# The last stage of a hybrid decoder step: eight of nine residual tiles are turned by DRAM blocks and VectorE instead of by TensorE

## The chip, the cores and the metric

The kernel runs on one core of one Trainium2 chip. The metric is device time in microseconds (us), the median of several runs. A profile of one execution comes beside it: it shows every instruction of every engine with its start, its duration and what released it.

## What is computed

One step of a one-layer decoder over 1024 prompt rows (plus 16 meta rows) and 32 sample rows, D = 1024. Only the end matters here:

```python
h = h + concat([y_a, y_b]) @ w_out
u = relu(rmsnorm(h, norm_ffn) @ w_up)          # FFN_HIDDEN = 4096
h = h + (u * u) @ w_down
y = rmsnorm(h, norm_final)                      # y_prompt (1024 x 1024), y_sample (32 x 1024)
```

All arrays are float32. The kernel splits each factor of a product into a high and a low fp32r part, and a product is high*high + high*low + low*high: three matmuls of 128x512 per 128 rows of the contraction.

## The kernel before

**Layout.** `hT` holds h transposed: feature on the partition, token along the row, eight groups of 128 features (`KT`), 32 sample tokens and 1024 prompt tokens. Tokens come in nine tiles: tile 0 is the 32 sample tokens (`NS`), tiles 1 to 8 are 128 prompt tokens each.

**The down product.** The contraction over 4096 hidden features runs in blocks. Blocks 0 to 3 (`BLOCKS`, 3584 features) go through a scheme of seven products for each pair of feature groups (`D_SEQ`, units of 12 matmuls in blocks 1 to 3); VectorE adds each unit from its PSUM bank into `hT` (`down_rows`, L3453). In the last block, products 5 and 6 are each followed by a `change_basis` add over `hT` (L3439). When product 5 has been added for all four pairs, the left half of h (tiles 1 to 4, and tile 0) is final and `fin_w` becomes 1; after product 6 the right half (tiles 5 to 8) is final and `fin_w` becomes 2.

**The last stage.** The last 512 hidden features (`LAST_PAIRS`) are multiplied the other way round: token on the partition, features along the row, so that the result is y's own layout. For each tile `last_down` runs two units (`half` 0 and 1), each of 12 matmuls of 128x512 (L2555, L2556, L2560) into one PSUM bank. The bank must hold that tile of h in the same layout beforehand: `seed_h` puts it there with eight TensorE transposes of 128x128 (L2540), the identity being the other operand. `SEEDS` says ahead of which tile's products which tiles are seeded: (1, 2) ahead of tile 1, (0, 3) ahead of tile 3, (4, 5), (6, 7), and (8) alone. Tile 0 has no products in this stage; its bank is free again once VectorE has read it (`fin_y`).

**After the products.** ScalarE squares each finished half and sums it (`square_half`, L1852). VectorE adds the two sums (`mean_square`, L3581 and L3582), GpSimd takes the power -1/2 (L1333), VectorE scales both halves of the tile from PSUM into one of five `y_tok` buffers (`scale_y`, L3589), SyncE (SP) stores it (L1043; L1040 for tile 0). The order of tiles is `FINAL` = 1, 2, 0, 3, ..., 8. Tile 8 has its own end, `weigh_last`. 

**Banks.** PSUM has eight banks in four pairs. Units of blocks 1 to 3 rotate over the even banks; tile t of the last stage takes both banks of one pair, in the same rotation. So tile t + 4 reuses the banks of tile t.

**Queues.** Each engine runs its instructions in order and waits at semaphores. SP issues nearly all transfers. Nothing is on SP's queue between the load of `norm_final` and the first store of y.

**A pattern that is already in the kernel.** In the middle of the kernel `slice_x` loads x in blocks of 32 tokens by 32 features (L772, 128 KB each, in runs of 128 bytes), and VectorE turns every 32x32 block with one instruction (`turn_slice`, L3222). The values kept for the attention part go to DRAM in the same way (`spill_blocks`, L780).

Of the kernel before, what the change touches and what calls it, by code (L numbers as in the profile page):

```python
# [10 lines left out]
F32 = mybir.dt.float32  # L11
F32R = mybir.dt.float32r

P = 128
# [64 lines left out]
def kept_cols(t):  # L79

    return (0, NS) if t == 0 else (NS + (t - 1) * P, P)
# [30 lines left out]
def build(nc, x_prompt, x_sample, state_conv_a, state_conv_qkv, state_ssm, meta_tokens, norm_mix, w_in,  # L112
# [4 lines left out]
    with ctx:  # L117
# [14 lines left out]
        def place(name, shape, dt, offset):  # L132
            return nc.alloc_sbuf_tensor_at(name, shape, dt, offset=offset)
# [147 lines left out]
        def scratch(name, shape):  # L281
            return nc.dram_tensor(name, shape, F32, kind="Internal").ap()
# [3 lines left out]
        At_d, X_d, Y_d = [scratch(n, [(NT - 1) * NH * P // SOLVED, BP]) for n in ("At_kept", "X_kept", "Y_kept")]  # L286
        At0_d, Y0_d = [scratch(n, [NB0, BP0]) for n in ("At0_kept", "Y0_kept")]
        o_d = scratch("o_kept_blocks", [SEQ, NH * P])
        D_d = scratch("decay_kept", [NT - 1, P, NH * P])
        k_d, v_d = [scratch(n, [SEQ, NH * P]) for n in ("k_kept_blocks", "v_kept_blocks")]  # L290
        gate_d = scratch("gate_kept_rows", [NH, P, TOK])
# [46 lines left out]
        yt = [place(f"y_tok{i}", [P, D], F32, R1 + 4096 * (1 + i)) for i in range(NY)]  # L338
        assert 4096 * (1 + NY) <= 2 * OPB
        y_last = yt[NT % NY]  # L340
        y_sq = [place(f"y_squares{i}", [P, 512], F32, RK + 2048 * i) for i in range(NSQ)]
        assert 2048 * NSQ <= 2 * OPB

# [92 lines left out]
        LAST_SET = len(U_SETS) + len(D_SEQ)  # L436

        FINAL = (1, 2, 0, 3, 4, 5, 6, 7, 8)
        SEEDS = {1: (1, 2), 3: (0, 3), 4: (4, 5), 6: (6, 7), 8: (8,)}

        def last_unit(q):
            return LAST0 + q

        def unit_tables():
            pairs, reads = [], []
            for u, (c, x) in enumerate(U_SEQ):
                pairs.append(FIRST_BANKS[u] if u < len(FIRST_BANKS) else CHAIN_BANK[x])
                reads.append(2 if (c, x) == (1, 2) else 1)
            for b, x, pair in D_SEQ:
                reads.append(len(SINGLE_READS[x]) if b else 1)  # L450
                pairs.append((pairs[-1] + 1) % 4 if b else CHAIN_BANK[x])
            banks = [(2 * i,) for i in pairs]
            for q in range(2 * (NT - 1)):
                banks.append((2 * ((pairs[-1] + 1 + q // 2) % 4) + q % 2,))
                reads.append(1)
            return banks, [READ0 + sum(reads[:u + 1]) for u in range(len(reads))]
# [31 lines left out]
        def set_made(s):  # L488
            return N_MIX + s + 1
# [68 lines left out]
        def scaled(m):  # L558
            return 2 + m + 1
# [14 lines left out]
        def op_loads(o):  # L574

            return FIRST_LOADS[2 + o % 2] + 16 * (o // 2 + 1)
# [95 lines left out]
        def hrow(f):  # L672

            return (f + 4) % KT
# [52 lines left out]
        def _(sp):  # L727
# [1138 lines left out]
        def _(pe):  # L1866
# [647 lines left out]
            def down(b, x, pair):  # L2514
                u, s = D_UNIT[b, x, pair], D_SET[b, x, pair]
                high, low = down_set(b, set_h, s), down_set(b, set_l, s)
                if b == 0:
                    if pair == 0:
                        pe.wait_ge(low_s, FIRST_LOW + x + 1)
                    product(u, s, high, low, op0_h[x], op0_l[x], x >= 4)  # L2520
                else:
                    o = NP * (b - 1) + x
                    if pair == 0:
# [3 lines left out]
            def seed_h(t):  # L2527

                o, c = kept_cols(t)
                pe.wait_ge(smp_dve, scaled(COUPLES))  # L2530
                if t == 0:
                    pe.wait_ge(acc_read_dve, read(LAST0 - 1))
                else:
                    pe.wait_ge(fin_w, 1 if t <= (NT - 1) // 2 else 2)
                    for half in range(2):
                        pe.wait_ge(acc_read_dve, banks_read_before(last_unit(2 * (t - 1) + half)))
                    if t == 4:
                        pe.wait_ge(fin_y, 1)
                for k in range(KT):
                    ins = pe.matmul(final_bank(t, k // 4)[0:c, P * (k % 4):P * (k % 4) + P], hT[:, hrow(k), o:o + c], eye,  # L2540
                                    start=(k % 4 == 0), stop=(t == 0 and k % 4 == 3), is_transpose=True)
                if t == 0:
                    ins.then_inc(fin_turned, 1)

            def last_down(i):

                cols = slice(P * i, P * i + P)
                for half in range(2):
                    u = last_unit(2 * i + half)
                    if u == LAST0:  # L2550
                        pe.wait_ge(u_scaled, 2 * UP_PAIRS + LT)
                    if i == 0:
                        pe.wait_ge(w_high, set_made(LAST_SET + 2 * half + 1))
                    for k in range(LT):
                        pe.matmul(unit_bank(u), u_h[:, k, cols], wx_h[half][:, k, :], start=False, stop=False)  # L2555
                        pe.matmul(unit_bank(u), u_l[:, k, cols], wx_h[half][:, k, :], start=False, stop=False)  # L2556
                    if i == 0:
                        pe.wait_ge(w_low, set_made(LAST_SET + 2 * half + 1))
                    for k in range(LT):
                        ins = pe.matmul(unit_bank(u), u_h[:, k, cols], wx_l[half][:, k, :], start=False, stop=(k == LT - 1))  # L2560
                    ins.then_inc(acc_done, 1)

            for i in range(len(WHOLE)):
# [16 lines left out]
            for b, x, pair in D_SEQ:  # L2580
                down(b, x, pair)
                if (b, x, pair) == (0, 0, 0):
                    sample_down_rest(0)
                if (b, x, pair) == (0, NP - 1, PAIRS - 1):
                    sample_down_half(1)
                if b and (x, pair) == (1, 0):
                    sample_down_rest(b)
                if 1 <= b < len(BLOCKS) - 1 and (x, pair) == (NP - 1, 1):
                    sample_down_half(b + 1)
                if b == len(BLOCKS) - 1 and (x, pair) == (2, 0):  # L2590
                    sample_down_last()
# [9 lines left out]
        def _(dve):  # L2601
# [990 lines left out]
            def weigh_last():  # L3592
# [12 lines left out]
                dve.tensor_scalar(y_last[:, ACT_LAST:D], y_last[:, ACT_LAST:D], rx[:, t:t + 1], None,  # L3605
                                  ALU.mult).then_inc(fin_y, 1)

            dve.wait_ge(s_norm, 48)
# [33 lines left out]
```

## Time and the profile before

| | |
|---|---|
| median of 3 runs | 1227.67 us (1226.44 to 1227.85) |
| the profiled execution, its own time | 1225.72 us |
| its span, first to last instruction | 1223.9 us |
| TensorE busy | 1211.6 us, 99% of the span |
| VectorE busy | 799.4 us, 65% |
| ScalarE busy | 462.9 us, 38% |
| GpSimd busy | 646.4 us, 53% |
| DMA, mean over the span | 130 GB/s |

"Busy" of an engine is the time in which it ran an instruction; PE is TensorE's matmuls, PEld its weight loads, DVE is VectorE, ACT ScalarE, POOL GpSimd, SP SyncE, and a q behind a name is that engine's issue of transfers. PEclk is the granted TensorE clock, 1.00 being 2.4 GHz. Matmuls overlap in the pipeline, so the duration of one (389 ns) is longer than the distance between two (227 ns).

### The profile page before, as it was taken

To read this page: it belongs to the slowest core of one execution; us is meant where nothing else is said; L and a number is where in the kernel's file an instruction comes from. 1 tells how busy PE (TensorE), PEld (TensorE's weight loads), DVE (VectorE), ACT (ScalarE), POOL (GpSimd) and SP (SyncE) were. 2 spreads that over 40 slices of the span, in tenths; PEclk is the share of its full clock that TensorE was granted. 3 is DMA by queue.
4 is the path that set the end of the run, shared out by engine and by line. 5 is a ranking of instruction groups with operands and counts; after the bars stand their busy time and mean duration, and the time that the engine had idled before them with its cause. 6 is when DMAs were issued, how large, how long until landed. Compare 5 with 4: busy or idle time off the path is not lost.

```text
span 1223.9 us, 20135 instructions
## 1 busy us (share of the span) xinstructions
PE 1211.6 (99%) x7704; PEld 1064.4 (87%) x7704; DVE 799.4 (65%) x1275; ACT 462.9 (38%) x810; POOL 646.4 (53%) x501
## 2 busy tenths in 40 slices
PE   8999999999999999999999999999999999999998
PEld 7899999899999999998788888888787878877886
DVE  5556899546676766547896766555667657556742
ACT  6556654321222223235333333323434443333412
POOL 3333110112222112125988889787789989887720
PEclk9999999999999999999999999999999999999999
DMA  7163674853635444521254535343745452542012
GB/s 227 47 122 95 175 195 84 224 153 102 166 82 143 113 92 96 109 81 35 78 184 142 163 116 171 134 151 129 271 120 203 172 168 74 206 137 70 18 57 86
DMA packets 236034, 158.83 MB, mean 130 GB/s; under 512 B 103431, under 2 KB 209187, under 8 KB 233250
## 3 DMA queue, kind: packets, MB, share of 16 engines
q1 hardware_dynamic: 214738, 142.39, 39.7%
q10 hardware_dynamic: 21200, 15.14, 4.3%
q8 instruction: 62, 1.02, 0.3%
q14 instruction: 34, 0.28, 0.1%
HBM read 107.18 MB, written 50.33 MB: 129 GB/s over the span
## 4 chain that ended last, share of the span: by engine, by line
PE 95%; DVE 2%; issue 1%; POOL 1%; ACT 0%; DMA 0%; POOLq 0%; SPq 0%; DVEq 0%; ACTq 0%
PE banks L2427 16%; PE banks L2429 15%; PE banks L2430 15%; PE banks L1873 11%; PE banks L1875 11%; PE banks L1874 11%; PE banks L2458 1%; PE banks L2444 1%; PE banks L2555 1%; PE banks L2556 1%; PE banks L2560 1%; PE banks L2103 1%; PE banks L2096 1%; PE banks L1948 1%; PE banks L2129 1%
## 5 line engine op out<-in xcount | busy, mean ns | idle before, releaser
L1873 PE MATMUL banks<-xn_high,w_high 128*128 128x384 f32 (+1 forms) x656 | 220.5, 336 | 0.3 <-DVE xn_low L2634 0.3
L1875 PE MATMUL banks<-xn_high,w_low 128*128 128x384 f32 (+1 forms) x656 | 213.3, 325 | 0.0
L1874 PE MATMUL banks<-xn_low,w_high 128*128 128x384 f32 (+1 forms) x656 | 213.1, 325 | 0.0
L1074 POOL TENSOR_TENSOR w_low<-w_raw,w_high 128x1024 fp32r<-128x1024 f32 x30 | 77.0, 2568 | 216.4 <-ACT w_high L1346 216.4
L3453 DVE TENSOR_TENSOR hT<-hT,banks 128x512 f32<-128x512 f32 x148 | 98.3, 684 | 97.6 <-PE banks L2430 96.4
L2427 PE MATMUL banks<-op_high,set_high 128*128 128x512 f32 x336 | 131.6, 392 | 0.0
L2429 PE MATMUL banks<-op_low,set_high 128*128 128x512 f32 x336 | 130.8, 389 | 0.0
L2430 PE MATMUL banks<-op_high,set_low 128*128 128x512 f32 x336 | 130.7, 389 | 0.0
L1873 PEld LDWEIGHTS banks<-xn_high,w_high 128*128 128x128 f32 x656 | 123.2, 188 | 4.6 <-issue 1.2
L1874 PEld LDWEIGHTS banks<-xn_low,w_high 128*128 128x128 f32 x656 | 123.5, 188 | 0.0
L1875 PEld LDWEIGHTS banks<-xn_high,w_low 128*128 128x128 f32 x656 | 123.2, 188 | 0.0
L1224 POOL TENSOR_TENSOR set_low<-w_up_sum,set_high 128x512 fp32r<-128x512 f32 x58 | 96.6, 1670 | 29.7 <-ACT set_high L1684 29.7
L2427 PE MATMUL banks<-up_high_T,set_high 128*128 128x512 f32 x248 | 97.7, 394 | 0.9 <-POOL set_low L1224 0.9
L2430 PE MATMUL banks<-up_high_T,set_low 128*128 128x512 f32 x248 | 96.6, 390 | 0.0
L2429 PE MATMUL banks<-up_low_T,set_high 128*128 128x512 f32 x248 | 96.6, 389 | 0.0
L1224 POOL TENSOR_TENSOR set_low<-w_up_raw,set_high 128x512 fp32r<-128x512 f32 x49 | 75.6, 1544 | 30.2 <-ACT set_high L1684 30.2
L2427 PE MATMUL banks<-up_high_B,set_high 128*128 128x512 f32 x204 | 79.9, 392 | 0.0
L2429 PE MATMUL banks<-up_low_B,set_high 128*128 128x512 f32 x204 | 79.4, 389 | 0.0
L2430 PE MATMUL banks<-up_high_B,set_low 128*128 128x512 f32 x204 | 79.4, 389 | 0.0
L1684 ACT ACTIVATE set_high<-w_up_sum 128x512 fp32r<-128x512 f32 x58 | 36.6, 632 | 111.2 <-PE banks L2430 84.3
L2427 PEld LDWEIGHTS banks<-op_high,set_high 128*128 128x128 f32 x336 | 63.1, 188 | 15.1 <-issue 2.2
L1298 POOL TENSOR_TENSOR set_low<-w_down,set_high 128x512 fp32r<-128x512 f32 x36 | 66.4, 1851 | 17.6 <-ACT set_high L1793 17.6
(432 smaller groups left out, 2768.1 us busy)
## 6 DMA issues: line engine op xcount, KB each, us to landing
op_raw<-ops_kept SPq DMA_DIRECT2D x21, 1024.0 KB, 5.0
w_up_raw<-in_w_up SPq DMA_DIRECT2D x16, 1024.0 KB, 6.5
w_raw<-in_w_in SPq DMA_DIRECT2D x28, 512.0 KB, 5.0
ops_kept<-u_rows SPq DMA_DIRECT2D x28, 512.0 KB, 2.7
ops_kept<-u_T SPq DMA_DIRECT2D x42, 256.0 KB, 2.3
w_down_half<-in_w_down SPq DMA_DIRECT2D x3, 2048.0 KB, 8.3
w_down<-in_w_down SPq DMA_DIRECT2D x24, 256.0 KB, 4.1
w_raw<-in_w_out SPq DMA_DIRECT2D x8, 512.0 KB, 4.6
```

What stands on the lines that cost most here:

```text
L1074: pool.tensor_tensor(w_l[n % 2][:, :, :], w_raw[n % 2][:, :, :], w_h[n % 2][:, :, :].bitcast(F32), ALU.subtract).then_inc(w_low, 1)
L1224: pool.tensor_tensor(set_l[s % 4][:, :, :], up_source_at(s), set_h[s % 4][:, :, :].bitcast(F32), ALU.subtract).then_inc(w_low, 1)
L1298: pool.tensor_tensor(down_set(b, set_l, s), down_source(b, pair, PRODUCTS[x][0]), down_set(b, set_h, s).bitcast(F32), ALU.subtract).then_i ...
L1684: act.activation(set_h[s % 4][:, :, :], up_source(c, name), ACT.Copy).then_inc(w_high, 1)
L1873: pe.matmul(bank[:, 0:w], w_h[n % 2][:, k, :], hi[:, c0:c0 + w], start=(k == first), stop=False)
L1874: pe.matmul(bank[:, 0:w], w_h[n % 2][:, k, :], lo[:, c0:c0 + w], start=False, stop=False)
L1875: ins = pe.matmul(bank[:, 0:w], w_l[n % 2][:, k, :], hi[:, c0:c0 + w], start=False, stop=(k == last))
L1948: ins = pe.matmul(in_bank(n, 0)[:, 0:w], weights[:, k, :], part[:, k, 0:w], start=start, stop=stop)
L2427: pe.matmul(bank, high[:, j, :], op_high[:, j, :], start=(j == 0 and not begun), stop=False, skip_group_check=True)
L2429: pe.matmul(bank, high[:, j, :], op_low[:, j, :], start=False, stop=False, skip_group_check=True)
L2430: ins = pe.matmul(bank, low[:, j, :], op_high[:, j, :], start=False, stop=(j == n - 1), skip_group_check=True)
L3453: dve.tensor_tensor(hc, hc, both, ALU.add if sign > 0 else ALU.subtract).then_inc(acc_read_dve, 1)
```

## The change

Only tile 1 is still seeded by TensorE. For the others SP writes the columns of `hT` to a scratch tensor `h_d` in DRAM (`send_h`) and reads them back (`load_h`) so that each 32x32 block lies in SBUF with its feature on the partition; VectorE then transposes all blocks of a half at once, straight into the accumulator bank (`turn_h`). Tile 0 is turned into `y_tok` buffer 0 and needs no bank. The buffers lie where operands of the last products and a part of w_down were. `UNIT_BANKS` puts the last four units of block 3 in the odd banks, and `last_down` waits for the turned tile.

```diff
+        h_d = scratch("h_kept_rows", [D, KEPT])
...
-        SEEDS = {1: (1, 2), 3: (0, 3), 4: (4, 5), 6: (6, 7), 8: (8,)}
+        SLICES = [16 * (P // QUAD) * n for n in (5, 4)]
...
-            banks = [(2 * i,) for i in pairs]
+            banks = [(2 * i + (u >= len(pairs) - PAIRS),) for u, i in enumerate(pairs)]
...
-            return unit_bank(last_unit(2 * (t - 1) + half) if t else last_unit(2 * 3 + half))
+            return unit_bank(last_unit(2 * (t - 1) + half)) if t else yt[0][:, 512 * half:512 * half + 512]
...
+            quads = {2: 4, 3: 9, 4: 9, 0: 9, 5: 12, 6: 12, 7: 17, 8: 17}[t]
+            return (op_load[0], op_loads(20) + 16 * quads) if t in (2, 5, 6) else (op_load[1], op_loads(19) + 16 * quads)
...
+            def send_h(c0, n, sent):
+                sp.dma_start(h_d.rearrange("(k p) c -> p k c", p=P)[:, :, c0:c0 + n], hT[:, :, c0:c0 + n]).then_inc(sent, 16)
+
+            def load_h(t, load):
+
+                o, c = kept_cols(t)
+                for i in range(c // QUAD):
+                    cols = slice(o + QUAD * i, o + QUAD * i + QUAD)
+                    sp.dma_start(h_tile(t)[QUAD * i:QUAD * i + QUAD, :].rearrange("r (k c) -> r k c", c=QUAD),
+                                 h_d[:, cols].rearrange("(k r) c -> r k c", r=QUAD)).then_inc(load, 16)
+
+            sp.wait_ge(fin_w, 1)
+            send_h(NS + P, P, x_slice[0])
+            send_h(NS + 2 * P, 2 * P, x_slice[1])
+            send_h(0, NS, x_slice[1])
+            sp.wait_ge(x_slice[0], SLICES[0] + 16)
+            sp.wait_ge(w_low, set_made(D_SET[len(BLOCKS) - 1, 5, PAIRS - 1]))
+            load_h(2, op_load[0])
+            sp.wait_ge(x_slice[1], SLICES[1] + 32)
+            load_h(3, op_load[1])
+            load_h(4, op_load[1])
+            load_h(0, op_load[1])
+            sp.wait_ge(fin_w, 2)
+            send_h(NS + 4 * P, 2 * P, x_slice[0])
+            send_h(NS + 6 * P, 2 * P, x_slice[1])
+            sp.wait_ge(acc_done, done(LAST0 - 1))
+            sp.wait_ge(x_slice[0], SLICES[0] + 32)
+            load_h(5, op_load[0])
+            load_h(6, op_load[0])
+            sp.wait_ge(x_slice[1], SLICES[1] + 48)
+            load_h(7, op_load[1])
+            load_h(8, op_load[1])
             for t in FINAL[:-1]:
...
-                pe.wait_ge(smp_dve, scaled(COUPLES))
-                if t == 0:
-                    pe.wait_ge(acc_read_dve, read(LAST0 - 1))
-                else:
-                    pe.wait_ge(fin_w, 1 if t <= (NT - 1) // 2 else 2)
...
+                if i:
+                    pe.wait_ge(x_slice_t, h_turned(i + 1))
...
+            seed_h()
             for t in range(1, NT):
-                for seeded in SEEDS.get(t, ()):
-                    seed_h(seeded)
                 last_down(t - 1)
...
+            def turn_h(t):
+
+                dve.wait_ge(*h_loaded(t))
+                for half in range(2):
+                    dve.wait_ge(acc_read_dve, banks_read_before(last_unit(2 * (t - 1) + half)))
+                for half in range(2):
+                    ins = dve.transpose(final_bank(t, half), h_tile(t)[:, 512 * (1 - half):512 * (2 - half)])
+                ins.then_inc(x_slice_t, 1)
...
+            turn_h(2)
+            turn_h(3)
+            turn_h(4)
+            turn_few()
             dve.wait_ge(s_norm, 48)
             for t in FINAL[:-1]:
                 mean_square(t)
                 if t:
                     scale_y(t, 0).then_inc(acc_read_dve, 1)
                     scale_y(t, 1).then_inc(acc_read_dve, 1)
+                    if t + 4 < NT:
+                        turn_h(t + 4)
```

`turn_few` is the same for tile 0: two transposes of 32x512 into `y_tok`. Each `load_h` of a prompt tile is four transfers ("quads") of 128 KB, tile 0 is one quad. `h_loaded` makes tiles 3, 4 and 0 wait for all nine of their quads together, tiles 5 and 6 for their eight, tiles 7 and 8 for their eight.

## Rows read from the trace of the kernel before

**Rows 1.** The page: busy time of TensorE, and its granted clock in 40 slices

```profile
PE 1211.6 (99%) x7704; PEld 1064.4 (87%) x7704; DVE 799.4 (65%) x1275; ACT 462.9 (38%) x810; POOL 646.4 (53%) x501
...
PEclk9999999999999999999999999999999999999999
```

**Rows 2.** Busy time in stretches of the last stage; last: clock, DMA share, GB/s

```profile
1166.80:1178.60 11.80, 11.80 (x62) 10.07 (x61) 4.68 (x7) 2.06 (x6) 3.04 (x2) 1.00 0.04 17
1178.60:1189.50 10.90, 10.90 (x66) 9.35 (x66) 4.64 (x12) 3.31 (x10) 1.66 (x3) 1.00 0.26 94
1189.50:1211.20 21.70, 21.70 (x106) 18.20 (x105) 5.57 (x13) 4.82 (x14) 1.65 (x3) 1.00 0.21 85
```

**Rows 3.** The chain that ended last, by time: start us, length us, what

```profile
1166.86 1.75 PE banks L2540 x16
1168.60 0.23 PE banks L2555
...
1173.15 0.91 PE banks L2560 x4
...
1179.50 1.75 PE banks L2540 x16
```

**Rows 4.** TensorE's groups from 1150 us on, shapes kept apart

```profile
L2540 PE MATMUL banks<-c_main,hT 128*128 128x128 f32 x64 | 7.8, 273 | 0.0
L2540 PE MATMUL banks<-c_main,hT 128*32 128x128 f32 x8 | 1.0, 272 | 0.0
```

**Rows 5.** VectorE's block transposes: into PSUM, and in SBUF

```profile
L2938 DVE STREAM_TRANSPOSE banks<-v_tile 128x512 f32<-128x512 f32 x8 | 5.8, 726 | 0.2
L3044 DVE STREAM_TRANSPOSE yb_full<-o_blocks 128x512 f32<-128x512 f32 x7 | 5.0, 710 | 0.2
```

**Rows 6.** VectorE in order of time: start us, length us, what, idle before

```profile
1156.79 1.84 DVE L3439 TENSOR_TENSOR hT<-hT 128x512 f32<-128x512 f32 x1
...
1167.81 2.02 DVE L3439 TENSOR_TENSOR hT<-hT 128x512 f32<-128x512 f32 x1
1174.89 0.16 DVE L3581 TENSOR_TENSOR ssx<-sso 128x1 f32<-128x1 f32 x1 [5.06 <-ACT y_squares L1852]
1175.08 0.15 DVE L3582 TENSOR_SCALAR ssx<-ssx 128x1 f32<-128x1 f32 x1
1175.90 1.41 DVE L3589 SCALAR_TENSOR_TENSOR y_tok<-banks,rx,norm_final_b 128x512 f32<-128x512 f32 x2 [0.67 <-POOL rx L1333]
...
1216.37 0.69 DVE L3596 TENSOR_TENSOR y_tok<-banks,norm_final_b 128x512 f32<-128x512 f32 x1 [1.19 <-ACT y_squares L1852]
```

**Rows 7.** SP's queue in order of time: eight block loads; the last stage

```profile
513.43 6.73 SPq L772 DMA_DIRECT2D x_slice<-in_x_prompt  x8
...
1145.12 0.33 SPq L1036 DMA_DIRECT2D norm_final_b<-in_norm_final  x1
1177.34 5.72 SPq L1043 DMA_DIRECT2D out<-y_tok  x2
```

**Rows 8.** DMA, 519 to 522 us (128-byte reads); 188 to 196 us (128-byte writes)

```profile
GB/s 217 219 217 212 209 213 193 200 220 217 219 207 202 189 137 155 201 220 219 212 210 212 217 213 218 218 218 212 212 212 208 184 177 184 217 196 169 74 41 41
DMA packets 4593, 0.58 MB, mean 193 GB/s; under 512 B 4593, under 2 KB 4593, under 8 KB 4593
...
GB/s 0 0 0 0 0 0 0 0 0 0 0 0 0 0 0 0 0 0 0 0 0 50 147 143 131 155 143 146 128 124 81 147 173 172 161 150 149 136 147 148
```

**Rows 9.** The block loads of x: SP's issue, ns shortest/median/longest

```profile
L772 SPq DMA_DIRECT2D x_slice<-in_x_prompt x32: 335/596/1941, 445.9 to 519.6; - x32
```

**Rows 10.** One us of the stores of S_sample, runs of 512 bytes; GB/s last

```profile
249.00:250.00 1.00, 1.00 (x7) 1.00 (x7) 0.10 (x1) 0.00 (x0) 0.00 (x0) 1.00 1.15 348
```

**Rows 11.** Stores of y: KB and us to landing; GB/s from 1177 to 1186 us

```profile
out<-y_tok SPq DMA_DIRECT2D x7, 512.0 KB, 2.6
...
GB/s 0 0 0 0 0 364 400 382 437 419 328 0 0 0 0 0 0 0 0 0 0 0 0 0 0 0 0 0 0 400 419 382 400 419 310 0 0 0 0 255
```

**Rows 12.** GpSimd in order of time: the low parts of the last weights

```profile
1158.04 11.24 POOL L1328 TENSOR_TENSOR w_last_low<-w_last_raw,w_last_high 128x1024 fp32r<-128x1024 f32 x4
```

More of the change, by code:

```diff
@@ L340, in build @@
         y_last = yt[NT % NY]
+        h_late = [place(f"h_blocks_late{i}", [P, 2, D], F32, a)
+                  for i, a in enumerate((R1 + 4096 * (1 + NY), RK + 2048 * NSQ, RK + 2048 * NSQ + 8192))]
+        h_second = place("h_blocks_second", [P, D], F32, R1 + 2 * OPB + 24576)
+        h_few = place("h_blocks_few", [QUAD, D], F32, R1 + 2 * OPB + 24576 + 4096)
+        assert 4096 * (1 + NY) + 8192 <= 2 * OPB and 2048 * NSQ + 16384 <= 2 * OPB
         y_sq = [place(f"y_squares{i}", [P, 512], F32, RK + 2048 * i) for i in range(NSQ)]
@@ L463, in final_bank, with h_turned, h_loaded, h_tile @@
         def final_bank(t, half):
-            return unit_bank(last_unit(2 * (t - 1) + half) if t else last_unit(2 * 3 + half))
+            return unit_bank(last_unit(2 * (t - 1) + half)) if t else yt[0][:, 512 * half:512 * half + 512]
+        def h_turned(t):
+            return N_OUT + t - 1
+        def h_loaded(t):
+            quads = {2: 4, 3: 9, 4: 9, 0: 9, 5: 12, 6: 12, 7: 17, 8: 17}[t]
+            return (op_load[0], op_loads(20) + 16 * quads) if t in (2, 5, 6) else (op_load[1], op_loads(19) + 16 * quads)
+        def h_tile(t):
+            if t in (0, 2):
+                return (h_few if t == 0 else h_second)[:, :]
+            return h_late[(t - 3) // 2][:, (t - 3) % 2, :]
         def done(u):
@@ L2522, in down @@
                     o = NP * (b - 1) + x
+                    if pair == 0 and (b, x) == (len(BLOCKS) - 1, NP - 1):
+                        pe.wait_ge(smp_dve, scaled(COUPLES))
                     if pair == 0:
@@ L2525, in down, with seed_h @@
                     product(u, s, high, low, op_h[op_slot(o)], op_l[op_slot(o)], False)
-            def seed_h(t):
-                o, c = kept_cols(t)
-                pe.wait_ge(smp_dve, scaled(COUPLES))
-                if t == 0:
-                    pe.wait_ge(acc_read_dve, read(LAST0 - 1))
-                else:
-                    pe.wait_ge(fin_w, 1 if t <= (NT - 1) // 2 else 2)
[L2535 to L2538, printed above, removed]
+            def seed_h():
+                o, c = kept_cols(1)
+                pe.wait_ge(fin_w, 1)
+                for half in range(2):
+                    pe.wait_ge(acc_read_dve, banks_read_before(last_unit(half)))
                 for k in range(KT):
[L2540 to L2543, printed above, removed]
+                    pe.matmul(final_bank(1, k // 4)[:, P * (k % 4):P * (k % 4) + P], hT[:, hrow(k), o:o + c], eye,
+                              start=(k % 4 == 0), stop=False, is_transpose=True)
             def last_down(i):
                 cols = slice(P * i, P * i + P)
+                if i:
+                    pe.wait_ge(x_slice_t, h_turned(i + 1))
                 for half in range(2):
@@ L2554, in last_down @@
                     for k in range(LT):
-                        pe.matmul(unit_bank(u), u_h[:, k, cols], wx_h[half][:, k, :], start=False, stop=False)
-                        pe.matmul(unit_bank(u), u_l[:, k, cols], wx_h[half][:, k, :], start=False, stop=False)
+                        pe.matmul(unit_bank(u), u_h[:, k, cols], wx_h[half][:, k, :], start=False, stop=False,
+                                  skip_group_check=i > 0)
+                        pe.matmul(unit_bank(u), u_l[:, k, cols], wx_h[half][:, k, :], start=False, stop=False,
+                                  skip_group_check=i > 0)
                     if i == 0:
@@ L2559, in last_down @@
                     for k in range(LT):
-                        ins = pe.matmul(unit_bank(u), u_h[:, k, cols], wx_l[half][:, k, :], start=False, stop=(k == LT - 1))
+                        ins = pe.matmul(unit_bank(u), u_h[:, k, cols], wx_l[half][:, k, :], start=False, stop=(k == LT - 1),
+                                        skip_group_check=i > 0)
                     ins.then_inc(acc_done, 1)
@@ L3606, in weigh_last, with turn_few @@
                                   ALU.mult).then_inc(fin_y, 1)
+            def turn_h(t):
+                dve.wait_ge(*h_loaded(t))
+                for half in range(2):
+                    dve.wait_ge(acc_read_dve, banks_read_before(last_unit(2 * (t - 1) + half)))
+                for half in range(2):
+                    ins = dve.transpose(final_bank(t, half), h_tile(t)[:, 512 * (1 - half):512 * (2 - half)])
+                ins.then_inc(x_slice_t, 1)
+            def turn_few():
+                dve.wait_ge(*h_loaded(0))
+                for half in range(2):
+                    ins = dve.transpose(final_bank(0, half)[0:NS, :], h_few[:, 512 * (1 - half):512 * (2 - half)])
+                ins.then_inc(fin_turned, 1)
+            turn_h(2)
+            turn_h(3)
+            turn_h(4)
+            turn_few()
             dve.wait_ge(s_norm, 48)
```

## The prediction

> **What bounds the kernel now.** I read the page first. TensorE is busy for 99% of the span and its granted clock is 1.00 (2.4 GHz) in every slice [rows 1]. In the stretches of the last stage it is busy all of the time, VectorE less than half of it, and the DMA engines stand at 4 to 26% of their time [rows 2]. The chain of waits then shows what TensorE does there: the last unit of block 3 ends at 1166.86 us, and from there the chain is seeds and products of the last stage without a gap [rows 3]. Sixteen transposes take 1.75 us, 0.109 us each. A tile's 24 matmuls run from 1168.60 to 1174.06 (the start of the last four, 1173.15, and their 0.91): 5.46 us; the next tile's from there to 1179.50: 5.44 us [rows 3]. The stage is then 72 transposes (64 and 8 in two shapes of the same length [rows 4]), 7.9 us, and 8 x 5.45 = 43.6 us of products: 51.5, which puts its end at 1218.3. The span ends at 1223.9. The 5.6 us between are the norm and the store of tile 8, which the change leaves alone. So each us of transposes that TensorE loses is a us of the end, as long as nothing else is late.
>
> **What is removed.** 72 - 8 = 64 transposes: 64 x 0.109 = 7.0 us, all on the path that sets the end.
>
> **What is added, and when it must be there.** The one transposed tile is ready at 1166.86 + 0.87 = 1167.73. Tile t then starts at 1167.73 + 5.45 (t - 1): tile 2 at 1173.2, 3 at 1178.6, 4 at 1184.1, 5 at 1189.5, 6 at 1195.0, 7 at 1200.4, 8 at 1205.9, end at 1211.3. A tile's turn is two block transposes into PSUM, 2 x 0.726 = 1.45 us [rows 5].
>
> The starting gun is `fin_w` = 1 at 1156.79 + 1.84 = 1158.63, the second at 1167.81 + 2.02 = 1169.83 [rows 6]. SP has nothing on its queue in between [rows 7], and the store that follows (1177.34) has five buffers, so SP may be late by several tiles without being waited for.
>
> *Rates.* A quad is 1024 runs of 128 bytes, as the `x_slice` loads are. Where only such loads ran, 4593 packets went in 3 us: 0.67 us a quad, 193 GB/s [rows 8]. This includes the start of a dip; I take 0.65. SP needs 6.73 us for eight issues in a row, 0.84 each, at a place where a 512 KB weight load was ahead of them in the same queue [rows 7], and 0.60 in the median [rows 9], so the issue does not limit an already full queue. Sends have runs of 512 and 1024 bytes; the nearest row is the store of `S_sample`, in runs of 512 bytes, at 348 GB/s [rows 10]: 1.5 us for 512 KB, 3.0 us for 1 MB. A store of 512 KB in long rows lands 2.6 us after its issue [rows 11]; at the 420 GB/s or so of such a store [rows 11] 1.25 us of it are data, and some 1.3 latency, which I split into 0.9 ahead of the data and 0.4 behind it.
>
> *First half.* Data starts at 1158.7 + 0.9 = 1159.6. Tile 2's columns are through at 1161.1, tiles 3 and 4 at 1164.1, tile 0 (one quad's worth of short runs) at 1164.8. Tile 2's landing frees SP at 1161.5; its four quads lie in the rings behind the other sends, so their data runs from 1164.8 to 1167.4, landing 1167.9. VectorE is busy with the last `change_basis` until 1169.83, turns tile 2 until 1171.3, and TensorE wants it at 1173.2: 1.9 us to spare. SP sees the second landing at about 1165.3 and issues nine quads; data until 1167.4 + 9 x 0.65 = 1173.3, landing 1173.8. Tiles 3, 4 and 0 are turned by 1175.3, 1176.7 and 1178.1; tile 3 is wanted at 1178.6: 3.3 us to spare.
>
> *Second half.* SP has issued the nine at about 1171.5 and sends tiles 5 to 8; 2 MB of data follow the quads, 1173.3 to 1179.3. Tiles 5 and 6 have landed in DRAM at 1176.7, so SP waits little, and their eight quads run behind the last send, 1179.3 to 1184.5, landing 1185.0. Turn of tile 5: 1185.0 to 1186.5, wanted at 1189.5: 3.0 us to spare. Quads of tiles 7 and 8 until 1189.7, landing 1190.2.
>
> *VectorE.* One tile of norm costs it 0.35 + 0.67 of waiting for GpSimd + 1.41 = 2.45 us [rows 6]. It norms tile 1 from 1178.1 to 1180.6 (now 1174.89), waits for tile 5, and then works without a gap: norm 2, turn 6 until 1190.4 (wanted 1195.0); norms 0 and 3, turn 7 until 1196.7 (wanted 1200.4); norm 4, turn 8 until 1200.6 (wanted 1205.9); norms 5, 6 and 7, the last when ScalarE has squared tile 7 (products end 1205.9): until 1209.3. `weigh_last` needs half 0 of tile 8, done at 1208.6 and squared 0.8 later, 1209.4. So the tail is not moved. Seven turns of 1.45 and 1.4 for tile 0 (in SBUF, 0.71 each [rows 5]) add 11.6 us of VectorE work in a stage where it idled for more than half of 44 us [rows 2].
>
> The other edits cost nothing. Odd banks for the last four units of block 3: the same banks pairwise, read by the same adds, and the odd banks' earlier users (the sample rows) are long done. ScalarE's squares of tile 0 wait for `turn_few`, 1178.1, before tile 2's banks are even wanted back. GpSimd's low parts, 1158.04 to 1169.28 [rows 12], are wanted by the second unit's last four matmuls, now at 1167.73 + 4.5 = 1172.3: 3.0 us of cover instead of 3.9; if that cover were gone, each us late would be one of the end. The stores of y start some 10 us later, at about 1186 to 1188, behind the last quads; the first buffer is wanted again by the norm of tile 5 at 1200.6, and tile 0's store, the one it waits for, is issued at about 1193 and lands 2 us later.
>
> **Sum.** -7.0 + 0 of stalls. Profiled span 1223.9 - 7.0 = 1216.9; own time 1225.7 - 7.0 = 1218.7. The median of the runs shown is 2.0 us above the profiled run's time; from the median it is 1227.67 - 7.0 = 1220.7.
>
> **A rule weighed.** A transpose into PSUM costs TensorE 0.109 us per 128x128, 0.87 per tile [rows 3]; the new way costs VectorE 1.45 per tile [rows 5] and the DMA engines 2.6 us of reading and 1.5 of writing [rows 8, 10], nearly five times the work. The Trainium skill (VectorE: DVE Perf Modes, Rules for kernel authors) says to transpose 128x128 on TensorE when PSUM will do as destination, and (The three transpose paths) that VectorE turns 32x32 blocks only. Read by price alone it speaks against the change, and a stage whose end is set by VectorE or DMA would bear it out (the second and third rival). I think the row on idle engines outweighs it.
>
> **What isn't in the trace.** No row reads 128-byte runs of a DRAM tensor written moments ago, and none writes runs of 1 KB. Quads: from below 0.60 us (the peaks of 220 GB/s of the `x_slice` loads [rows 8]), from above the 128-byte writes, about 147 GB/s or 0.90 us [rows 8]. I take 0.65, a read like theirs. Sends: from 348 [rows 10] to about 420 GB/s [rows 11]. A faster case gains nothing, since all of it is hidden. With quads at 0.90, 21 of them stand ahead of tile 5: 21 x 0.25 = 5.3 us later, 2.3 more than there is to spare. Ahead of tile 3 there are 13: 3.3 us later, just nothing to spare.
>
> The Trainium skill (DMA: Bandwidth & Descriptors, Specifications) has runs under 512 bytes below line rate, as a read-modify-write; by the trace they move at 193 GB/s or 147 against 348, so the trace agrees in kind. It gives no price for runs of 128 bytes, so it would change the sum only through these rows.
>
> **Rivals.**
>
> 1. *Forecast: all is hidden*, -7.0, 1220.7. For it: every wait has 1.9 to 5 us to spare. Chance 0.72.
>
> 2. *Tile 5 (or 3) is late and the gain is cut.* The rings are full from 1159.6 to 1189.7 and tile 5 is the deadline with least to spare. Quads at 0.90 give a stall of 2.3 us: 1223.0. With 2 us more of latency over the four landings ahead of it, 1225. Against it: `x_slice` has the same shape and 0.65. Chance 0.15.
>
> 3. *VectorE becomes the bound.* It has 31 us of turns and norms between 1169.8 and 1209.3, in order, and a turn that waits for its load holds up the norms behind it. From the turn of tile 5 to the norm of tile 7 it is serial: 3.9 + 6.35 + 3.9 + 7.35 = 21.5 us, from 1186.5 to 1208.0 if nothing waits, 1.3 before the 1209.3 of above. If the norm were 0.4 us longer or tile 5 2 us late, the end would move by 1 to 2 us: 1222. Chance 0.06.
>
> 4. *Slower than before.* One mechanism: reading back 128-byte runs from a DRAM tensor with a row pitch of 4224 bytes is far slower than from x (pitch 4096). To lose 2.5 us the stall must be 9.5, that is tile 5 later by 12.5: 12.5 / 21 = 0.60 more a quad. It decides from 1.25 us a quad, 105 GB/s, on; at 1.5 us the stall is 14.9 and the time 1235. No row is that slow. Chance 0.05.
>
> 5. *No gain*: a stall between 4.5 and 9.5, the same mechanism at 1.0 to 1.25 us a quad: 1226 to 1230. That the transposes were free on TensorE is excluded by [rows 3]. Chance 0.02.
>
> **Range and chances.** What can be told from no change is about 0.2%, 2.5 us. The runs spread by 1.4 and the profiled one lies 0.7 below them, so even a sure -7.0 holds 1219 to 1222; the bound of the quads reaches 1223.0 and some latency adds half a us. Low 1218.9, high 1223.6: this leaves out the rest of rival 2, and rivals 4 and 5. Faster: 0.72 + 0.06 and nearly all of rival 2, 0.91. Same 0.04, slower 0.05.
>
> **What the profile after would show.** L2540 with 8 transposes instead of 72; TensorE busy without gap from 1166.9 to about 1211.3. Two transposes of 0.73 us for each of tiles 2 to 8 on VectorE, the first at 1169.8, tile 3's at about 1173.8, tile 5's at 1185.0. DMA share near 1 from 1160 to 1190, at 190 to 350 GB/s. First store of y at 1186 to 1188. I am wrong if matmul L2555 of tile 3 or 5 waits for a transpose, if quads take 0.8 us or more, or if the first matmul of tile 5 is after 1190.

## The result, and the profile after

The changed kernel takes 1220.38 us in the median (1218.66 to 1221.64) against 1227.45 of the kernel before (now with a fourth run): a ratio of 0.9943, 95% interval 0.9931 to 0.9955, or 7.07 us less. 1220.7 was forecast. A second series gave 1219.62 against 1227.81, 0.9937 (0.9924 to 0.9949), 8.2 us less. The intervals reach from 5.5 to 9.3 us, so the medians alone don't tell the gain to better than a us or two.

The profiled execution is 1221.64 us long with a span of 1219.8, only 4.1 below the one of before. Most of the difference from 7.0 lies far ahead of the change. First the same 20 us of both kernels, before and then after (the last three columns are granted clock, DMA share and GB/s):

```profile
40.00:60.00 20.00, 20.00 (x127) 18.17 (x126) 12.32 (x16) 12.66 (x23) 9.39 (x16) 1.00 0.21 56
```

```profile
40.00:60.00 20.00, 20.00 (x118) 17.68 (x117) 11.23 (x16) 11.42 (x21) 9.31 (x22) 0.91 0.15 38
```

With it and slightly longer waits in the first 20 us, the first transpose of the last stage comes at 1169.05 instead of 1166.69, 2.36 us later. The lower clock (0.91 from 40 to 60 us) isn't in the changed kernel's second profile and is in those of five of the eight experiments. It lies 1100 us ahead of the last stage. So I measure the change in a stretch of its own, the **stage length**: from the first transpose of tile 1 to the first of the last four matmuls of tile 8. Before, that was 1166.69 to 1217.26, 50.57 us. After, by TensorE in order of time:

```profile
1169.05 1.04 PE L2588 MATMUL banks<-c_main,hT 128*128 128x128 f32 x8
...
1192.19 0.50 PE L2603 MATMUL banks<-w_last_high,u_last_high 128*128 128x512 f32 x1 [0.33 <-DVE banks L3664]
...
1213.19 1.07 PE L2610 MATMUL banks<-w_last_low,u_last_high 128*128 128x512 f32 x4
```

44.14 us: 6.43 less. The eight transposes are where [rows 3] had sixteen, the other 64 are gone, and there is one wait, at the first matmul of tile 5, for VectorE's turn (0.33 us of idle time; the stage is 0.64 longer than without a wait, as the floor below shows). From the last four matmuls to the end of the span it is 6.61 us, 6.64 before.

VectorE, in order of time:

```profile
1159.14 1.84 DVE L3489 TENSOR_TENSOR hT<-hT 128x512 f32<-128x512 f32 x1
...
1170.17 2.04 DVE L3489 TENSOR_TENSOR hT<-hT 128x512 f32<-128x512 f32 x1
1172.13 1.31 DVE L3664 STREAM_TRANSPOSE banks<-h_blocks_second 128x512 f32<-128x512 f32 x2
1179.14 2.50 DVE L3664 STREAM_TRANSPOSE banks<-h_blocks_late 128x512 f32<-128x512 f32 x4 [5.71 <-DMA h_blocks_few<-h_kept_rows]
1181.56 1.25 DVE L3671 STREAM_TRANSPOSE y_tok<-h_blocks_few 32x512 f32<-32x512 f32 x2
...
1190.82 1.32 DVE L3664 STREAM_TRANSPOSE banks<-h_blocks_late 128x512 f32<-128x512 f32 x2 [5.70 <-DMA h_blocks_late<-h_kept_rows]
...
1212.63 0.68 DVE L3646 TENSOR_TENSOR y_tok<-banks,norm_final_b 128x512 f32<-128x512 f32 x1
```

Tile 3's turn waits 5.7 us for its load and tile 5's as long. And SP's queue:

```profile
1161.01 2.27 SPq L1058 DMA_DIRECT2D h_kept_rows<-hT  x3
1164.19 5.84 SPq L1065 DMA_DIRECT2D h_blocks_second<-h_kept_rows  x4
1170.07 5.97 SPq L1065 DMA_DIRECT2D h_blocks_late<-h_kept_rows  x8
1176.08 0.56 SPq L1065 DMA_DIRECT2D h_blocks_few<-h_kept_rows  x1
1176.69 1.70 SPq L1058 DMA_DIRECT2D h_kept_rows<-hT  x2
1182.09 12.44 SPq L1065 DMA_DIRECT2D h_blocks_late<-h_kept_rows  x16
1194.58 2.43 SPq L1095 DMA_DIRECT2D out<-y_tok  x2
```

The rates behind it, in stretches (last: DMA share, GB/s):

```profile
1164.00:1170.00 6.00, 6.00 (x32) 5.05 (x32) 5.86 (x5) 0.00 (x0) 6.00 (x3) 1.00 1.03 244
1170.00:1171.00 1.00, 1.00 (x6) 0.83 (x6) 0.96 (x2) 0.00 (x0) 1.00 (x1) 1.00 0.23 36
1171.00:1178.00 7.00, 7.00 (x33) 5.79 (x32) 2.44 (x3) 1.37 (x4) 0.65 (x1) 1.00 1.09 171
1178.00:1184.00 6.00, 6.00 (x29) 4.95 (x28) 4.15 (x9) 2.53 (x8) 0.56 (x1) 1.00 1.08 351
1184.00:1190.00 6.00, 6.00 (x28) 4.99 (x27) 1.12 (x2) 2.13 (x8) 0.00 (x0) 1.00 1.12 180
```

Quads alone move at 171 to 180 GB/s, 0.73 to 0.77 us each; the sends at 351, as [rows 10] had it. Between the quads of tile 2 and the next nine the rings (the queues from which the DMA engines draw their work) are nearly empty for a us.

### The profile page after: what moved, and what is told of

Read it like the earlier page. It is cut to its first block, busy times and chain, and to the rows that moved or that the text cites. A ratio compares the mean times of both kernels' runs of the same rounds, so it can differ in the third digit from the quotient of the medians.

```text
span 1219.8 us, 20051 instructions
## 1 busy us (share of the span) xinstructions
PE 1206.3 (99%) x7640; PEld 1059.5 (87%) x7640; DVE 808.0 (66%) x1291; ACT 462.5 (38%) x810; POOL 646.0 (53%) x501
## 4 chain that ended last, share of the span: by engine, by line
PE 89%; DVE 3%; SPq 2%; DMA 2%; issue 1%; POOL 1%; ACT 0%; POOLq 0%; DVEq 0%
PE banks L2479 15%; PE banks L2481 15%; PE banks L2482 15%; PE banks L1925 11%; PE banks L1927 11%; PE banks L1926 11%; SPq L1065 1%; PE banks L2510 1%; PE banks L2496 1%; DMA x_tok<-in_x_prompt 1%; PE banks L2155 1%; DMA h_kept_rows<-hT 1%; DVE y_tok L3639 1%; PE banks L2148 1%; PE banks L2181 1%
```

## The experiments

Two numbers are read from every run: the stage length, and how long after SP's first send the turns of tiles 3 and 5 begin. In all that send h TensorE's first transpose is 8.04 us after that send. So tile 3 is wanted at 8.04 + 0.87 + 2 x 5.44 = 19.8, its turn (1.3) has to begin by 18.5; tile 5 is wanted at 30.7, and its turn has to begin by 29.3.

**The floor.** Everything that brings h to the eight tiles is gone.

```diff
-            sp.wait_ge(fin_w, 1)
-            send_h(NS + P, P, x_slice[0])
...
-            load_h(8, op_load[1])
...
-                if i:
-                    pe.wait_ge(x_slice_t, h_turned(i + 1))
+                if i >= 4:
+                    pe.wait_ge(acc_read_dve, read(last_unit(2 * i - 7)))
+                elif i:
+                    pe.wait_ge(acc_read_dve, banks_read_before(last_unit(2 * i + 1)))
...
-                        pe.matmul(unit_bank(u), u_h[:, k, cols], wx_h[half][:, k, :], start=False, stop=False,
+                        pe.matmul(unit_bank(u), u_h[:, k, cols], wx_h[half][:, k, :], start=(i > 0 and k == 0), stop=False,
...
-            turn_h(2)
-            turn_h(3)
-            turn_h(4)
-            turn_few()
+            dve.memset(yt[0][0:NS, :], 1.0).then_inc(fin_turned, 1)
...
```

> This kernel leaves h out of tiles 0 and 2 to 8 in the last stage: no send, no load, no block transpose, and no TensorE seed for them either (the first matmul of each such half starts the bank afresh), so y is computed from the last block's products alone for these tiles. It is the floor: what the stage costs when turning h is free. Stage length is taken from the first transpose of tile 1 to the first of the last four matmuls of tile 8: 50.57 us before, 44.14 after. Theory A (64 transposes were worth 7.0 us and the change keeps all of it but a stall of 0.5 at tile 5): 43.6 us, no idle TensorE, and a time 7.0 to 7.2 us below the kernel before. Theory B (the writes of VectorE into PSUM, the DMA traffic or the waits also slow the matmuls of the stage): clearly below 43.6, and a median more than 1 us below the changed kernel.

Measured: 1218.99 us (1218.06 to 1220.00), ratio 0.9932 (0.9918 to 0.9947). TensorE waits for nothing in the stage, which is 1166.09 to 1209.59, 43.50 us:

```profile
1166.09 1.04 PE L2567 MATMUL banks<-c_main,hT 128*128 128x128 f32 x8
...
1209.59 1.07 PE L2591 MATMUL banks<-w_last_low,u_last_high 128*128 128x512 f32 x4
```

50.57 - 43.50 = 7.07 us is what 64 transposes cost, 0.110 each. The changed kernel pays 0.64 of that back in its profiled execution (44.14), and the traffic and the PSUM writes slow no matmul: its second profile, below, has no wait and the floor's 43.50. Theory A by the stage. By the time it is less clear: the floor is 8.5 us below the kernel before (interval 6.5 to 10.1), where 7.0 to 7.2 were expected, and its median is 1.4 us below the changed kernel's first series and 0.6 below the second. The series overlap.

**The changed kernel again**, beside the later experiments.

> The changed kernel itself, beside the kernels of this call. Theory A (the 0.5 us wait at tile 5 is the usual case, quads taking 0.73 to 0.79 us from one execution to the next): median 1220.0 to 1220.8, stage 43.5 to 44.5 us. Theory B (it was an accident of one execution): no wait, stage 43.5.

Measured: 1219.62 us (1219.03 to 1220.60), ratio 0.9937 (0.9924 to 0.9949). Stage 43.50, no wait. VectorE:

```profile
1177.01 2.50 DVE L3664 STREAM_TRANSPOSE banks<-h_blocks_late 128x512 f32<-128x512 f32 x4 [4.98 <-DMA h_blocks_few<-h_kept_rows]
...
1188.47 1.32 DVE L3664 STREAM_TRANSPOSE banks<-h_blocks_late 128x512 f32<-128x512 f32 x2 [5.50 <-DMA h_blocks_late<-h_kept_rows]
```

SP's first send is at 1159.61: tile 5's turn begins 28.9 us after it, in time by 0.4, where the first profile had 29.8, late by 0.5. Theory B by its numbers: no wait, stage 43.50, and the median is below A's 1220.0. Three experiments below leave everything up to tile 5's turn in time as it is (even banks, quads from x, more work on VectorE); their turns begin at 28.9 to 29.1 us, without a wait either. One profile in five has the wait, but the other four are in time by only 0.2 to 0.4 us: the load sits on the edge.

**Even banks for the last four units of block 3.**

```diff
-            banks = [(2 * i + (u >= len(pairs) - PAIRS),) for u, i in enumerate(pairs)]
+            banks = [(2 * i,) for u, i in enumerate(pairs)]
```

> Only the odd banks are undone: the last four units of block 3 go to the even banks again, so that the odd bank of each pair was last written by TensorE for the sample rows alone, in parts. Theory A (the bank edit is there for what a matmul without start finds in its bank, not for time): the time and the stage are those of the changed kernel, 43.5 to 44.1 us and 1219 to 1221, and y comes out different, since in the odd halves of tiles 2 to 4 some products replace the turned h instead of being added to it. Theory B (even banks make the turns or the units wait): TensorE waits at a unit of block 3 or VectorE's first turn is late, and the stage is longer by a us or more.

Measured: 1220.15 us (1219.82 to 1221.13), ratio 0.9949 (0.9926 to 0.9972), stage 43.50, the turns of tiles 3 and 5 at 17.3 and 28.9 us. The odd banks cost and bring no time. What they are for shows in the values: with even banks y_prompt is off by 0.35 of its size, and y_sample isn't. Theory A. That the products replace the turned h in the odd halves of tiles 2 to 4 fits this, but which elements are off isn't known. So a matmul that is to add to what VectorE wrote into a bank depends on what TensorE wrote there before, and the edit of `UNIT_BANKS` is a part of the change that can't be left out.

**The send of tiles 7 and 8 behind the quads of 5 and 6.**

```diff
             send_h(NS + 4 * P, 2 * P, x_slice[0])
-            send_h(NS + 6 * P, 2 * P, x_slice[1])
             sp.wait_ge(acc_done, done(LAST0 - 1))
             sp.wait_ge(x_slice[0], SLICES[0] + 32)
             load_h(5, op_load[0])
             load_h(6, op_load[0])
+            send_h(NS + 6 * P, 2 * P, x_slice[1])
```

> Only the order on SP's queue changes: the send of tiles 7 and 8 (1 MB) is issued behind the eight quads of tiles 5 and 6 instead of ahead of them. Theory A (tile 5 is late because of what stands ahead of it in one stream of data): its quads land about 2.8 us earlier (1 MB at 365 GB/s), the turn of tile 5 starts 27 us after fin_w = 1 instead of 29.8, the wait of 0.5 us at tile 5 is gone and the stage is 43.65 us; tiles 7 and 8 are still in time. Median 0.5 us below the changed kernel, too little to tell by the clock. Theory B (SP's issue, not the data, sets when the quads land): the quads land at most 1 us earlier and the wait stays or shrinks by less than that.

Measured: 1220.03 us (1219.54 to 1220.39), ratio 0.9941 (0.9926 to 0.9955); stage 43.51, no wait. But tile 5's turn begins at 28.4 us, only 0.5 to 1.4 earlier than in the changed kernel, where 2.8 were expected. A megabyte less ahead of the quads, and nearly the same landing: SP issues the send at 1174.85 and the first quad of tile 5 at 1180.14, 5.3 us later, about as in the changed kernel (5.4, from 1176.69 to 1182.09, and 5.2 in its second profile). That is the wait for the landing; the megabyte left out would have filled time in which these quads couldn't run anyway. That there is no wait decides nothing, since the changed kernel's second profile has none either. By size it is theory B, at most 1 us earlier, against that second profile (0.5), and between the two against the first (1.4).

**Quads that read x.**

```diff
-                                 h_d[:, cols].rearrange("(k r) c -> r k c", r=QUAD)).then_inc(load, 16)
+                                 xp_blocks[:, :, max(t - 1, 0) * P + QUAD * i:max(t - 1, 0) * P + QUAD * i + QUAD]).then_inc(load, 16)
```

> The quads read x_prompt (row pitch 4096 bytes, written before the launch) in the same runs of 128 bytes, instead of the scratch tensor (pitch 4224, written microseconds ago); everything else stays, so tiles 0 and 2 to 8 get x in place of h. Theory A (reading what was just written, or its pitch, costs the difference between my 0.65 us a quad and the measured 0.79): 0.65 us a quad here, eight quads of tiles 5 and 6 in 5.2 us of data instead of 6.3, the load of tile 5 lands at least 2 us earlier after fin_w = 1 and its wait is gone. Theory B (any 128-byte read into SBUF at this place takes 0.79, for instance because the mix of 0.67 in x_slice was a favourable one): the same 6.3 us and the same wait.

Measured: 1219.10 us (two runs, 1218.52 and 1219.67), ratio 0.9933 (0.9913 to 0.9953), stage 43.50, turns at 17.4 and 29.0 us. The changed kernel's second profile has 17.4 and 28.9. Theory B: the loads land when they did, so neither the pitch nor the fresh data makes a difference that this one profile can show, and 0.65 us a quad was read at a favourable place.

**More data ahead of tile 5: 512 KB and 1 MB.** Both send columns of tile 5 (or 5 and 6) to a tensor of their own first. The edit of the 1 MB kernel:

```diff
+        h_more = scratch("h_more", [D, 2 * P])
...
+            sp.dma_start(h_more.rearrange("(k p) c -> p k c", p=P), hT[:, :, NS + 4 * P:NS + 6 * P]).then_inc(x_slice[0], 16)
             send_h(NS + 4 * P, 2 * P, x_slice[0])
...
-            sp.wait_ge(x_slice[0], SLICES[0] + 32)
+            sp.wait_ge(x_slice[0], SLICES[0] + 48)
```

> The 1 MB send of tiles 5 and 6 is done twice, once to a scratch tensor of its own, ahead of the real one. It tells whether each us of data ahead of tile 5 is a us of the end. Theory A (one stream of data, a margin that is used up): tile 5 is turned 2.9 us later, TensorE waits 0.5 + 2.9 = 3.4 us there, and the stage is 47.0 us, the time about 2.9 us above the changed kernel and still 4 us below the kernel before. VectorE's backlog behind it may add up to 1.5 us at the end. Theory B (the queue has slack elsewhere, for instance the second MB is sent while SP waits anyway): less than 1.5 us is added.

> 512 KB more are sent ahead of tiles 5 and 6, half of what the kernel with the doubled send added. There TensorE stood for 2.6 us, and 1.5 us later its granted clock was at half, the 1.2 GHz level, for about 3.4 us, which cost 1.9 us more than the wait itself; at the wait of 0.5 us in the changed kernel the clock stayed at 1.00. Theory A (only a wait of the longer kind brings the clock down): a wait of 1.5 to 2.0 us here, clock 1.00 behind it, stage 45.0 to 45.5. Theory B (a wait of this length brings it down too): 1.5 to 2 us on top, stage 47 or more.

Measured, 512 KB: 1221.36 us, ratio 0.9947 (0.9931 to 0.9963); tile 5's turn at 31.2 us, a wait of 1.75, stage 45.55. 1 MB: 1224.29 us, ratio 0.9973 (0.9960 to 0.9985); turn at 32.1, a wait of 2.60, stage 48.04. TensorE's first matmul of tile 5 in the two, and a later group of the second:

```profile
1193.37 0.50 PE L2605 MATMUL banks<-w_last_high,u_last_high 128*128 128x512 f32 x1 [1.75 <-DVE banks L3666]
```

```profile
1194.10 0.50 PE L2605 MATMUL banks<-w_last_high,u_last_high 128*128 128x512 f32 x1 [2.60 <-DVE banks L3666]
...
1196.60 1.91 PE L2612 MATMUL banks<-w_last_low,u_last_high 128*128 128x512 f32 x4
```

For 512 KB theory A holds. For 1 MB theory A's wait of 3.4 us was 0.8 too long and its stage of 47.0 was 1.0 too short; the time is 3.9 us above the changed kernel's first series instead of 2.9. The stage of the 512 KB kernel is 2.05 above the floor: the wait and 0.3 around it, the same 0.3 as in the changed kernel (0.33 and 0.64). That of the 1 MB kernel isn't explained so: 43.50 + 2.60 + 0.3 = 46.4, and 1.6 us are missing. Its stretches around the wait (last: clock, DMA share, GB/s):

```profile
1192.00:1194.00 2.00, 0.00 (x0) 0.00 (x0) 1.27 (x3) 0.23 (x2) 0.00 (x0) 1.00 1.19 186
...
1195.50:1197.00 1.50, 1.50 (x5) 1.15 (x4) 1.37 (x3) 0.00 (x0) 0.00 (x0) 0.50 1.14 179
1197.00:1199.00 2.00, 2.00 (x6) 1.54 (x5) 1.31 (x5) 0.45 (x1) 0.54 (x1) 0.55 1.18 341
1199.00:1201.00 2.00, 2.00 (x10) 1.64 (x9) 1.31 (x4) 0.23 (x2) 0.55 (x1) 1.00 0.74 285
```

Behind the wait the granted clock is 0.50 to 0.55, the 1.2 GHz level, and matmuls stand 0.43 us apart instead of 0.23 until 1198.9: eight of them, 1.6 us. In the kernel with 512 KB it stays at 1.00:

```profile
1191.00:1193.00 2.00, 0.62 (x3) 0.19 (x1) 1.00 (x2) 0.69 (x2) 0.00 (x0) 1.00 1.17 182
1193.00:1195.00 2.00, 1.63 (x7) 1.36 (x8) 1.29 (x5) 0.00 (x0) 0.56 (x1) 1.00 1.11 174
1195.00:1197.00 2.00, 2.00 (x11) 1.65 (x10) 1.87 (x3) 0.57 (x2) 0.00 (x0) 1.00 1.13 180
```

Each us that tile 5 is late is a us of the end. Behind the wait of 2.60 us the lower clock added 1.6 more; behind the one of 1.75 it added nothing. This is one profile of each. The doubled send's series spreads from 1222.37 to 1225.18, and its profiled execution, the longest, also has the early fall of the clock (0.91 from 40 to 60 us). How many executions had the late one isn't known.

**More work on VectorE behind the turns of tiles 6, 7 and 8.**

```diff
+                if t >= 6:
+                    spare = h_tile(t - 3 if t < 8 else 5)
+                    for half in range(2):
+                        dve.transpose(spare[:, 512 * half:512 * half + 512], h_tile(t)[:, 512 * (1 - half):512 * (2 - half)])
```

> Behind the turns of tiles 6, 7 and 8 VectorE transposes the same halves once more into a buffer that nobody reads: 3 x 1.3 = 4.0 us of work more, none of it ahead of the turn of its own tile. It tells how much room VectorE has in the rest of the stage. Theory A (its backlog from tile 5 on is without gaps until 1.7 us ahead of the last norm): TensorE waits 0 to 0.5 us at tile 7 or 8, and the time from the last four matmuls' start to the end of the span grows from 6.6 to about 8.9 us: 2.3 to 2.8 us in all. Theory B (VectorE has as much room as its busy share of 60 to 70% says): nothing is added.

Measured: 1221.40 us (1220.02 to 1222.03), ratio 0.9948 (0.9935 to 0.9962). Stage 43.53; from the last four matmuls (1211.88) to the end of the span (1220.2) it is 8.3 us instead of 6.6. VectorE at the end:

```profile
1213.37 1.41 DVE L3639 SCALAR_TENSOR_TENSOR y_tok<-banks,rx,norm_final_b 128x512 f32<-128x512 f32 x2 [0.66 <-POOL rx L1385]
1214.69 0.68 DVE L3646 TENSOR_TENSOR y_tok<-banks,norm_final_b 128x512 f32<-128x512 f32 x1
1215.29 0.15 DVE L3648 TENSOR_SCALAR ssx<-sso 128x1 f32<-128x1 f32 x1
1215.47 0.16 DVE L3650 SCALAR_TENSOR_TENSOR ssx<-sso,ssx 128x1 f32<-128x1 f32 x1
```

In the changed kernel L3650 waited 1.7 us for ScalarE, and 2.02 in its second profile, where tile 5 was in time as it was here (29.1 us); here it waits for nothing. 3.8 us of work added, 1.7 on the end: theory A, with 2 us of room. The 2.3 to 2.8 us expected were too many for that reason.

**Interleaved.** The send of tiles 5 and 6 goes in front of tile 4's quads. Two more edits come with it: tile 3 no longer waits for the quads of tiles 4 and 0, and the send of tiles 7 and 8 goes behind the quads of 5 and 6, as in the experiment above.

```diff
-            quads = {2: 4, 3: 9, 4: 9, 0: 9, 5: 12, 6: 12, 7: 17, 8: 17}[t]
+            if t == 3:
+                return x_slice[0], SLICES[0] + 80
+            quads = {2: 4, 4: 5, 0: 5, 5: 12, 6: 12, 7: 13, 8: 13}[t]
...
-            load_h(3, op_load[1])
+            load_h(3, x_slice[0])
+            sp.wait_ge(fin_w, 2)
+            send_h(NS + 4 * P, 2 * P, x_slice[1])
             load_h(4, op_load[1])
             load_h(0, op_load[1])
-            sp.wait_ge(fin_w, 2)
-            send_h(NS + 4 * P, 2 * P, x_slice[0])
-            send_h(NS + 6 * P, 2 * P, x_slice[1])
             sp.wait_ge(acc_done, done(LAST0 - 1))
-            sp.wait_ge(x_slice[0], SLICES[0] + 32)
+            sp.wait_ge(x_slice[1], SLICES[1] + 48)
             load_h(5, op_load[0])
             load_h(6, op_load[0])
-            sp.wait_ge(x_slice[1], SLICES[1] + 48)
+            send_h(NS + 6 * P, 2 * P, x_slice[0])
+            sp.wait_ge(x_slice[0], SLICES[0] + 96)
```

> The send of tiles 5 and 6 goes between the quads of tile 3 and those of tiles 4 and 0, so that the 5.3 us from its issue to its landing lie under data of other tiles; tile 3 waits for its own four quads only; the send of tiles 7 and 8 goes behind the quads of 5 and 6. Theory A (three waits of SP for a landing stand one after the other and leave the rings empty for about a us each): tile 3 is turned 14 to 15 us after fin_w = 1 (18.1 in the changed kernel), tile 5 at 24 to 25.5 (29.8), TensorE never waits, stage 43.5 us, the time is that of the floor, 0.3 to 0.6 us below the changed kernel, which the clock may not tell; the gain is margin. Theory B (the data alone sets the pace): tile 5 at 27 or later.

Measured: 1220.06 us (1218.98 to 1221.86), ratio 0.9941 (0.9928 to 0.9954). Stage 43.50, no wait. SP's first send is at 1160.06; VectorE:

```profile
1173.47 1.32 DVE L3666 STREAM_TRANSPOSE banks<-h_blocks_late 128x512 f32<-128x512 f32 x2 [0.98 <-DMA h_blocks_late<-h_kept_rows]
1180.13 1.32 DVE L3666 STREAM_TRANSPOSE banks<-h_blocks_late 128x512 f32<-128x512 f32 x2 [5.34 <-DMA h_blocks_few<-h_kept_rows]
...
1185.68 1.32 DVE L3666 STREAM_TRANSPOSE banks<-h_blocks_late 128x512 f32<-128x512 f32 x2 [0.76 <-DMA h_blocks_late<-h_kept_rows]
```

Tile 3 at 13.4 us and tile 5 at 25.6, 3.2 to 4.2 earlier than in the changed kernel with the same quads (theory A; tile 3 even ahead of it, tile 5 0.1 behind). For tile 5 the kernel with only the later send of tiles 7 and 8 had 28.4, so 2.7 us of this belong to the send that moved forward. Tile 3's gain isn't split between that and its own shorter wait. The margin at tile 5 grows from about 0 to 3.7 us, and the time is the same as the changed kernel's within the spread of both: there was at most 0.6 us to win.

## Why the prediction was right, and where its steps were off

- **What bounds the kernel, and the price of the transposes.** Right. 7.0 was forecast, 7.07 is what the floor shows by the stage length. That the medians of the first series are 7.07 apart too is chance; the second series is 8.2 apart.
- **All is hidden (the forecast).** Right to within 0.6 us. Of the changed kernel's two profiles one has no wait and one loses 0.64 us at tile 5, which is rival 2 in small; in the median neither can be seen. One of the signs named for being wrong came up in the first profile: tile 5's first matmul (L2603 in the changed kernel) waits for a transpose. Quads of 0.8 us or more didn't.
- **"3.3 us to spare" at tile 3 and "3.0 us to spare" at tile 5.** These terms were mis-sized; tile 5's turn began 28.9 to 29.8 us after the first send and not 26.3, later by 2.6 to 3.5, which is just the margin. That the time still came out is in this part luck. Measured: 0.4 and 1.1 at tile 3, -0.5 and +0.4 at tile 5. Two things are in it. A quad takes 0.73 to 0.77 us where I took 0.65: over the nine quads of tiles 3, 4 and 0 and the eight of 5 and 6, which have the rings to themselves, that is 1.4 to 2.0 us. I had picked a good 3 us of the `x_slice` loads, where its other stretches were slower (188 GB/s, 0.70 us a quad, at 472 to 473 us), and quads that read x in this stage landed no earlier. And "SP has issued the nine at about 1171.5": by its own clock that is 12.8 us after the first send; measured 15.6. I let SP run ahead of the data, from "the issue does not limit an already full queue". In fact each of tile 2's four issues took 1.0 to 2.0 us while the sends were draining, SP came to the nine quads as the rings ran empty (36 GB/s in 1170 to 1171), and it could issue the next send, and so begin its 5.3 us to the landing, only behind them.
- **The rates of the sends.** 351 GB/s, as taken from [rows 10].
- **VectorE.** Forecast: "the tail is not moved". Right, with L3650 still waiting 1.7 us for ScalarE. The two turns of a tile take 1.32 us together, where I took 2 x 0.73 from [rows 5]. The third rival isn't borne out at its size: with tile 5's turn 3.5 us later than forecast the end had to move by its 1 to 2 us at least, and it didn't move. From the end of that turn to the end of tile 7's norm VectorE took 20.6 us where the rival had 21.5. Only 3.8 us of added work moved the end, by 1.7.
- **Odd banks, GpSimd's low parts, later stores.** No time, as forecast (the odd banks are there for the values); the first store of y is issued at 1194.6, 33.6 us after the first send, where I had 28 or so, and nothing waits for it.
- **The rule weighed** (the Trainium skill, VectorE: DVE Perf Modes, Rules for kernel authors: a 128x128 transpose belongs on TensorE if PSUM will do). By price it is borne out, 0.88 us of TensorE per tile against 1.3 of VectorE and about 4.5 of DMA (four quads, 3.0, and 512 KB at 351 GB/s, 1.5). By the end of the kernel it is not, since TensorE sets it.
- **What I had missed** is the steepness of rival 2 and 4: I priced a late tile by its lateness alone. The kernel with the doubled send shows the clock taking 1.6 us more. No run has rival 2's wait of 2.3 us; had the clock fallen behind it as behind the wait of 2.60, it would have cost some 3.9 us by estimate (2.3 and the 1.6).

What stays open: why 128-byte reads dip below 200 GB/s in this stage more than at 519 to 522 us, and whether SP's issue has a part in their pace, since it issues 16 quads in 12.44 us, 0.78 each, no faster than they move (the DMA share of 1.08 to 1.12 in those stretches speaks for the engines); and what a wait between 1.75 and 2.60 us does to the clock.

## What to carry to other kernels

When one engine is busy to the last us, a price in its own time is the only one that counts: moving 7 us of work to VectorE, which needs one and a half times as much for it, and to DMA engines that need five times as much, is a gain of 7 us, as long as each piece lands before it is wanted. Work out that deadline piece by piece from the wait that can move (here TensorE's tiles, 5.44 us apart), and take rates from several stretches of the same kind, not from the best of them. In a chain of store, landing, load, put the next store ahead of the current loads, so that its landing is hidden; on this kernel that was worth some 2.7 us of margin (3.2 to 4.2 with the other two edits) and nothing of time.

## What the runs showed of the hardware

- A wait of 2.60 us of TensorE in the last stage was followed, 1.4 us after matmuls began again, by 3.4 us at the 1.2 GHz level; waits of 0.33 and 1.75 us were not.
- The four 1024-run transfers that SP issued behind 1.6 MB of sends took it 0.96 to 1.97 us each; the nine after them, begun as the rings ran empty, 0.56 to 1.00.
- A send of 1 MB issued right behind nine quads lands 5.1 to 5.3 us after its issue when another send of 1 MB follows it (two profiles of the changed kernel), and 5.2 when none does.
- With even banks for the last four units of block 3, matmuls that should add to what VectorE had put into PSUM gave a y_prompt off by 0.35 of its size; with the odd banks they add to it.
